# Strassen chunks of a two-layer decoder's MLP: six elementwise operations per chunk from VectorE to GpSimd, and a changed order of loads and VectorE work

**Trace summary.** One profiled execution on the slowest core, in us unless ns is written; L12 is line 12 of the kernel. 1 busy time (PEld: TensorE's weight loads), 2 busy tenths in 40 slices (PEclk: granted clock), 3 DMA queues, 4 the chain that ended last, 5 costly groups with the idle time before them and its releaser, 6 DMA issues.

```text
span 2175.9 us, 28332 instructions
## 1 busy us (share of the span) xinstructions
PE 2134.4 (98%) x9984; PEld 1733.5 (80%) x9984; DVE 1441.9 (66%) x2319; ACT 819.9 (38%) x1457; POOL 155.1 (7%) x201
## 2 busy tenths in 40 slices
PE   6999999999999999999999999999999999999998
PEld 5888888878888888888887866677888888888886
DVE  7424666678687687787778566767748658658656
ACT  4201454162234234234247356546222422422432
POOL 0000220010000000000010022321000000000004
PEclk9999999999999999999999999999999999999999
DMA  7444643304423323324222110211111021021021
GB/s 294 137 106 126 124 116 114 113 30 133 120 76 106 117 76 116 106 69 133 58 88 90 47 32 23 75 59 38 60 58 58 19 77 58 19 77 58 19 78 78
DMA packets 52433, 183.96 MB, mean 85 GB/s; under 512 B 7472, under 2 KB 7648, under 8 KB 52352
## 3 DMA queue, kind: packets, MB, share of 16 engines
q1 hardware_dynamic: 44640, 161.50, 23.0%
q0 software_dynamic: 4944, 16.96, 3.7%
q10 hardware_dynamic: 2768, 4.41, 0.5%
HBM read 174.43 MB, written 8.42 MB: 84 GB/s over the span
## 4 chain that ended last, share of the span: by engine, by line
PE 86%; DVE 6%; DMA 3%; ACT 2%; issue 2%; POOL 0%; SPq 0%; DVEq 0%; ACTq 0%
PE ps L2053 26%; PE ps L2055 26%; PE ps L2054 26%; DMA stage<-in_stream 2%; PE ps L2518 1%; PE ps L2548 1%; PE ps L2532 1%; PE ps L2156 1%; DVE wlo L1241 1%; ACT whi L742 1%; PE ps L2297 1%; PE ps L2282 1%; DMA early_place<-in_early 1%; PE ps L2286 1%; DVE ulo L1525 1%
## 5 line engine op out<-in xcount | busy, mean ns | idle before, releaser
L2053 PE MATMUL ps<-uhi,whi 128*128 128x512 f32 x1152 | 450.7, 391 | 3.7 <-DVE ulo L1525 1.4
L2054 PE MATMUL ps<-ulo,whi 128*128 128x512 f32 x1152 | 448.9, 390 | 0.0
L2055 PE MATMUL ps<-uhi,wlo 128*128 128x512 f32 x1152 | 448.8, 390 | 0.0
L2053 PE MATMUL ps<-whi,uhi 128*128 128x512 f32 x704 | 287.5, 408 | 2.4 <-ACT resid L1089 2.2
L2055 PE MATMUL ps<-whi,ulo 128*128 128x512 f32 x704 | 275.5, 391 | 0.0
L2054 PE MATMUL ps<-wlo,uhi 128*128 128x512 f32 x704 | 274.9, 391 | 0.0
L2053 PEld LDWEIGHTS ps<-uhi,whi 128*128 128x128 f32 x1152 | 216.5, 188 | 52.4 <-DVE wlo L1241 2.8
L2055 PEld LDWEIGHTS ps<-uhi,wlo 128*128 128x128 f32 x1152 | 216.3, 188 | 44.9
L2054 PEld LDWEIGHTS ps<-ulo,whi 128*128 128x128 f32 x1152 | 216.4, 188 | 44.5
L999 ACT ACTIVATE h_blocks<-ps 128x512 f32<-128x512 f32 x96 | 57.2, 596 | 515.3 <-PE ps L2055 515.3
L1735 DVE TENSOR_TENSOR resid<-ps,resid 128x512 f32<-128x512 f32 x336 | 217.5, 692 | 49.0 <-PE ps L2055 49.0
(11 more groups left out here) (300 smaller groups left out, 3328.6 us busy)
## 6 DMA issues: line engine op xcount, KB each, us to landing
stage<-in_stream SPq DMA_DIRECT2D x276, 512.0 KB, 3.6
aux<-in_early SPq DMA_DIRECT2D x8, 512.0 KB, 7.2
early_place<-in_early SPq DMA_DIRECT2D x8, 512.0 KB, 14.1
resid<-in_xt SPq DMA_DIRECT2D x8, 512.0 KB, 15.9
resid<-in_x POOLq DMA_DIRECT2D x8, 512.0 KB, 9.6
resid_dram<-resid ACTq DMA_DIRECT2D x8, 512.0 KB, 2.6
resid<-resid_dram POOLq DMA_DIRECT2D x8, 512.0 KB, 3.7
out<-resid SPq DMA_DIRECT2D x7, 512.0 KB, 2.7
```

The source lines that it names most:

```text
L2053: pe.matmul(dst, left_hi, right_hi, start=start, stop=False, skip_group_check=more)
L2054: pe.matmul(dst, left_hi, right_lo, start=False, stop=False, skip_group_check=more)
L2055: return pe.matmul(dst, left_lo, right_hi, start=False, stop=stop, skip_group_check=more)
```

**Timings so far.**

| | before |
|---|---|
| device time, median of 3 | 2178.61 us (2177.71 to 2180.14) |
| the profiled execution's own time / its span | 2177.71 us / 2175.9 us |
| granted TensorE clock, mean | 0.998 |
| busy over the span: PE, DVE, ACT, POOL | 98%, 66%, 38%, 7% |
| busy of the 83 us from 681 to 764: PE, DVE, ACT, POOL | 83.0, 62.1, 27.9, 0.0 us |
| busy of the 485 us from 1590 to 2075 (second MLP's loop): PE, DVE, ACT, POOL | 485, 315, 165, 0 us |
| distance of two groups of 24 matmuls (evacuations at 653.58 and 659.02) | 5.44 us |
| one operation on 128x1024 elements: DVE subtraction, ACT copy | 1.22 us, 1.05 us |

**Task.**

```python
D_MODEL, SEQ, D_FF = 1024, 1024, 4096          # all float32
mod = (cs @ ada_w[layer] + ada_b[layer])[:, None, :]
sh_m, sc_m, g_m, sh_f, sc_f, g_f = jnp.split(mod, N_MOD, axis=-1)
...
u = modulate(h, sh_f, sc_f)                     # u * (1 + scale) + shift
y = jnp.square(jax.nn.relu(u @ mlp_w_up[layer])) @ mlp_w_down[layer]
h = layer_norm(DEEPNORM_ALPHA * h + (1 + g_f) * y, ln_g[2 * layer + 1], ln_b[2 * layer + 1])
```

**Modification.** Per chunk, the sum `h_block(7)` (before in two halves) and five weight remainders (`low_by_pool`) are computed by GpSimd, with semaphores of their own; `h_block(8)` is one VectorE operation in place of two halves, between the additions of P7. VectorE's additions and remainders are reordered around them. In the stream of loads of the first MLP, vector block 2 now stands ahead of weight block 2, and vector block 3 ahead of weight block 3.

```diff
--- before.py
+++ after.py
@@ -161,11 +161,11 @@
     for c in range(CHUNKS):
         if c in SEVEN:
             w(*[W_MLP0 + 8 * c + j for j in SEVEN_LOADS[:4]])
-            ada(SC_KV + c, range(2))
+            ada(SC_KV + c, range(3))
             w(W_MLP0 + 8 * c + 2)
-            ada(SC_KV + c, range(2, 3))
+            ada(SC_KV + c, range(3, 4))
             w(W_MLP0 + 8 * c + 3)
-            ada(SC_KV + c, range(3, K))
+            ada(SC_KV + c, range(4, K))
             w(*[W_MLP0 + 8 * c + j for j in SEVEN_LOADS[6:]])
             continue
         w(*[W_MLP0 + 8 * c + j for j in CHUNK_LOADS])
@@ -443,9 +443,11 @@
         h_ready = sem("h_ready")
         h_squared = sem("h_squared")
         h_sums = sem("h_sums")
+        h_sums_by_pool = sem("h_sums_by_pool")
         h_low = sem("h_low")
         w_sums = sem("w_sums")
         w_low = sem("w_low")
+        w_low_by_pool = sem("w_low_by_pool")
         operand_hi = sem("operand_hi")
         rope_in = sem("rope_in")
         angle_ready = sem("angle_ready")
@@ -665,6 +667,24 @@
             for t in range(T):
                 norm_scale(0, t)
 
+            def seven_sums(q0, i):
+
+                pool.wait_ge(h_low, 8 * q0 + 3 + 8 * i)
+                pool.tensor_tensor(h_block(7), h_block(6), h_block(0), ALU.subtract).then_inc(h_sums_by_pool, 1)
+
+                def low_by_pool(n, hi, lo):
+
+                    pool.wait_ge(operand_hi, 15 * q0 + n + 15 * i)
+                    pool.tensor_tensor(w_part(lo), w_block(lo), fr(w_part(hi)), ALU.subtract).then_inc(w_low_by_pool, 1)
+
+                low_by_pool(7, 4, 2)
+                low_by_pool(9, 5, 0)
+                low_by_pool(11, 1, 7)
+                low_by_pool(13, 8, 6)
+                low_by_pool(15, 4, 3)
+
+            with pool.Fori(0, len(SEVEN)) as i:
+                seven_sums(0, i)
             for t in range(T):
                 norm_scale(1, t)
 
@@ -700,6 +720,8 @@
             load_rows(2)
             for t in range(T):
                 norm_scale(2, t)
+            with pool.Fori(0, len(SEVEN)) as i:
+                seven_sums(len(SEVEN), i)
             pool.wait_ge(h_written, 3 * T)
             pool.wait_ge(group_done, chunk_start(FIRST["mlp1"], CHUNKS - 1))
             load_rows(3)
@@ -1006,10 +1028,10 @@
                         act.wait_ge(w_sums, 4 * q0 + 4 + 4 * i)
                         high(w_part(4), w_block(5))
                         high(w_part(1), w_block(8))
-                        act.wait_ge(h_sums, 7 * q0 + 1 + 7 * i)
+                        act.wait_ge(h_sums, 4 * q0 + 1 + 4 * i)
                         high(h_part(4), h_block(5))
                     if u >= 6:
-                        act.wait_ge(h_sums, 7 * q0 + 2 + 3 * (u - 6) + 7 * i)
+                        act.wait_ge(h_sums, 4 * q0 + u - 4 + 4 * i)
                         high(h_part(2)[:, u - 6, :], h_block(3)[:, u - 6, :])
                 done("P7")
                 high(h_part(4), h_block(1))
@@ -1019,13 +1041,13 @@
                 up_weight(8)
                 up_weight(9)
                 done("P4")
-                act.wait_ge(h_sums, 7 * q0 + 6 + 7 * i)
+                act.wait_ge(h_sums_by_pool, q0 + 1 + i)
                 high(h_part(2), h_block(7))
                 high(w_part(1), w_block(7))
                 high(h_part(3), h_block(6))
                 high(w_part(8), w_block(6))
                 done("P2")
-                act.wait_ge(h_sums, 7 * q0 + 7 + 7 * i)
+                act.wait_ge(h_sums, 4 * q0 + 4 + 4 * i)
                 high(h_part(4), h_block(8))
                 high(w_part(4), w_block(3))
                 if with_ada:
@@ -1688,11 +1710,6 @@
 
                     v.tensor_tensor(w_block(dst), w_block(a), w_block(b), ALU.subtract).then_inc(w_sums, 1)
 
-                def weight_low(hi, lo, n):
-
-                    v.wait_ge(operand_hi, 15 * q0 + n + 15 * i)
-                    v.tensor_tensor(w_part(lo), w_block(lo), fr(w_part(hi)), ALU.subtract).then_inc(w_low, 1)
-
                 def low_of(hi, lo, n):
 
                     v.wait_ge(operand_hi, 15 * q0 + n + 15 * i)
@@ -1703,18 +1720,6 @@
                     v.wait_ge(h_squared, 8 * q0 + 7 + f + 8 * i)
                     v.tensor_tensor(h_block(6)[:, f, :], h_block(2)[:, f, :], h_block(3)[:, f, :],
                                     ALU.add).then_inc(h_sums, 1)
-
-                def second_sum(f):
-
-                    v.wait_ge(h_sums, 7 * q0 + 2 + 3 * f + 7 * i)
-                    v.tensor_tensor(h_block(7)[:, f, :], h_block(6)[:, f, :], h_block(0)[:, f, :],
-                                    ALU.subtract).then_inc(h_sums, 1)
-
-                def fourth_sum(f):
-
-                    v.wait_ge(h_sums, 7 * q0 + 3 + 3 * f + 7 * i)
-                    v.tensor_tensor(h_block(8)[:, f, :], h_block(1)[:, f, :], h_block(7)[:, f, :],
-                                    ALU.subtract).then_inc(h_sums, 1)
 
                 def half_low(f):
 
@@ -1744,50 +1749,46 @@
                 v.wait_ge(w_sums, 4 * q0 + 3 + 4 * i)
                 w_sum(8, 2, 7)
                 if with_ada:
-                    for k in range(2):
+                    for k in range(3):
                         vector(k)
                 up_low(2)
                 if with_ada:
-                    vector(2)
+                    vector(3)
                 up_low(3)
                 v.wait_ge(h_squared, 8 * q0 + 4 + 8 * i)
                 v.tensor_tensor(h_block(5), h_block(0), h_block(2), ALU.subtract).then_inc(h_sums, 1)
-                weight_low(4, 5, 1)
-                weight_low(1, 8, 2)
+                for n, hi, lo in ((1, 4, 5), (2, 1, 8)):
+                    v.wait_ge(operand_hi, 15 * q0 + n + 15 * i)
+                    v.tensor_tensor(w_part(lo), w_block(lo), fr(w_part(hi)), ALU.subtract).then_inc(w_low, 1)
                 low_of(4, 5, 3)
                 if with_ada:
-                    for k in range(3, K):
+                    for k in range(4, K):
                         vector(k)
                 half_sum(0)
                 half_low(0)
-                second_sum(0)
-                fourth_sum(0)
                 half_sum(1)
-                second_sum(1)
                 half_low(1)
-                fourth_sum(1)
-                add("P7", 0, 1, 2, 3)
-                v.wait_ge(h_sums, 7 * q0 + 7 + 7 * i)
+                add("P7", 0, 1, 2)
+                v.wait_ge(h_sums_by_pool, q0 + 1 + i)
+                v.tensor_tensor(h_block(8), h_block(1), h_block(7), ALU.subtract).then_inc(h_sums, 1)
+                add("P7", 3)
+                v.wait_ge(h_sums, 4 * q0 + 4 + 4 * i)
+                add("P4", 0)
                 low_of(4, 1, 6)
-                weight_low(4, 2, 7)
-                add("P4", 0, 1)
+                add("P4", 1, 2, 3)
                 low_of(5, 0, 8)
-                weight_low(5, 0, 9)
-                add("P4", 2, 3)
                 add("P2", 0, 1)
                 low_of(2, 7, 10)
-                weight_low(1, 7, 11)
                 add("P2", 2, 3)
                 add("P1", 0)
                 low_of(3, 6, 12)
-                weight_low(8, 6, 13)
-                add("P1", 1, 2, 3)
+                add("P1", 1)
+                up_low(8)
+                add("P1", 2, 3)
+                up_low(9)
+                add("P6", 0)
                 low_of(4, 8, 14)
-                weight_low(4, 3, 15)
-                add("P6", 0, 1, 2)
-                up_low(8)
-                add("P6", 3)
-                up_low(9)
+                add("P6", 1, 2, 3)
                 add("P5", 0, 1, 2, 3)
                 add("P3", 0, 1, 2)
                 if with_ada:
@@ -2423,31 +2424,31 @@
                                            more=not opens)
                         last.then_inc(group_done, 1)
 
-                pe.wait_ge(w_low, 7 * q0 + 1 + 7 * i)
+                pe.wait_ge(w_low, 2 * q0 + 1 + 2 * i)
                 pe.wait_ge(h_low, 8 * q0 + 1 + 8 * i)
                 if with_ada:
                     pe.wait_ge(sum_read, SUM_NUMBER[SC_KV] + 1 + i)
                 down("P7", (4, 5), (4, 5), True)
-                pe.wait_ge(w_low, 7 * q0 + 2 + 7 * i)
+                pe.wait_ge(w_low, 2 * q0 + 2 + 2 * i)
                 pe.wait_ge(h_low, 8 * q0 + 3 + 8 * i)
                 down("P4", (2, 3), (1, 8), False, after="P7")
-                pe.wait_ge(w_low, 7 * q0 + 3 + 7 * i)
+                pe.wait_ge(w_low_by_pool, 5 * q0 + 1 + 5 * i)
                 pe.wait_ge(h_low, 8 * q0 + 4 + 8 * i)
                 down("P2", (4, 1), (4, 2), True, after="P4")
-                pe.wait_ge(w_low, 7 * q0 + 4 + 7 * i)
+                pe.wait_ge(w_low_by_pool, 5 * q0 + 2 + 5 * i)
                 pe.wait_ge(h_low, 8 * q0 + 5 + 8 * i)
                 down("P1", (5, 0), (5, 0), True)
-                pe.wait_ge(w_low, 7 * q0 + 5 + 7 * i)
+                pe.wait_ge(w_low_by_pool, 5 * q0 + 3 + 5 * i)
                 pe.wait_ge(h_low, 8 * q0 + 6 + 8 * i)
```

(4 more changed lines are left out.)

**Effect.** The edit cost 0.94% of the run time.

| | before | after |
|---|---|---|
| device time, median | 2178.61 us | 2199.14 us (2197.61 to 2200.67, 5 runs) |
| ratio after / before | | 1.0094, 95% interval 1.0081 to 1.0108 |
| span of the profiled execution | 2175.9 us | 2196.9 us |
| busy over the span: PE, DVE, ACT, POOL | 98%, 66%, 38%, 7% | 98%, 65%, 37%, 17% |

A forecast was written before the change was run, and what follows sets the result against it. TensorE was taken to bound the twelve Strassen chunks. Load waits of 0.8 and 0.7 us less 0.2 at P4 made 1.3 us a chunk, 8 over six, of which 7 were taken: 2185.6 us, between 2179.0 and 2192.0.

The forecast's parts named there:

- P4's start: In each chunk, P4 no longer waits about 0.15 us for the evacuation of P7; counted as 0.2 us won.
- That TensorE bounds the chunks and gives nothing back: In the twelve Strassen chunks TensorE hardly waits, so work leaving VectorE frees no time by itself.
- The load order: First MLP: weight blocks 2 and 3 are requested later, so TensorE waits 0.8 and 0.7 us more per chunk.
- That GpSimd's work fits beside VectorE's: In the chunks, GpSimd's sum and remainders at 2.41 us each end before TensorE needs them, by 0.9 us at P2.
- 13 us of VectorE work per chunk: In each Strassen chunk, about 13 us of VectorE work goes to GpSimd.
- The other side: First MLP: block 2 lands 3.5 us after request, TensorE waits under 0.2 us: 2177.5 us; within 0.2% had chance 0.25.

**Why the prediction was wrong.**

**Main cause of the outcome.** The kernel took 20.5 us more for two causes of about the same size, neither of which needs the other. The new order of loads requests weight blocks 2 and 3 of each chunk of the first MLP one use later, which holds TensorE up by 9.8 us in six chunks; alone, in the kernel before, it cost 9.8 us (2189.23 against 2179.43 us). And GpSimd's weight remainders meet VectorE's remainders in SBUF, where one stands still while the other reads; with VectorE's order changed as well, the ones so delayed are those that P2 and P6 wait for, 7.0 + 3.6 us in twelve chunks (less 1.4 us won at P4's start). With the five remainders moved and VectorE's old order kept, the kernel took 2179.55 us, as before. With the loads' order put back and the rest changed, 9.7 us of cost remained (2189.13 us); with GpSimd's remainders replaced by memsets, which read nothing, and the rest changed, P2's and P6's waits vanished and the kernel took 2188.83 us.

**That TensorE bounds the chunks and gives nothing back: right.** The prediction said that work leaving VectorE frees no time by itself. Moving the five remainders to GpSimd, with no other change, left the time as it was (2179.55 against 2179.43 us).

**The load order: right in mechanism and nearly in size.** The prediction had weight block 2 requested one use later, as the second of two transfers in flight, which eats up the slack that TensorE had, and then block 3 as well: waits of 0.8 and 0.7 us at groups 4 and 5. Measured were 1.1 and 0.5 us per chunk, 9.8 us over six against 9; the landing, put at 4.4 us, took 4.6 in the chunk looked at.

**P4's start: right in size.** The prediction had it win 0.15 to 0.2 us a chunk; it won 1.4 us over the six chunks of the first MLP. The new order of loads alone won the same 1.4 us, and so did the rest of the change without it, so either is enough; with the five remainders alone moved, this start still lost 1.9 us.

**That GpSimd's work fits beside VectorE's: the step that failed.** The prediction gave GpSimd 2.41 us for a full tile, left VectorE's operations at their 1.22, and so put no cost on GpSimd's work. It compared GpSimd's end with TensorE's need (a margin of 0.9 us), and that comparison was sound: the first weight remainder ended at 1741.2 in a chunk of the second MLP where P2 could start at about 1742.0. What it left out is that the two engines' operations change each other's length. VectorE's remainder for P2 started at 1739.5 and at 1.22 us would have ended at 1740.7; it took 2.77 us and ended at 1742.3. The slack of this remainder the prediction did not look at. Before it was 2.9 us (over at 1722.9, P2's start at 1725.8). The new order puts the last sum of hidden blocks (`h_block(8)`), which waited 0.73 us for GpSimd's, and the first addition of P4 ahead of it, which left 1.2 us, and 1.55 us of standstill was more than that. The same happens at 1752.87, where an up weight's remainder of 2.81 us keeps an addition of P1 from freeing the bank for P6. Together 10.6 us, of a price of zero in the prediction.

The Trainium skill, "SBUF — State Buffer", section "Who interferes with whom", states this as a rule: a VectorE instruction with two SBUF inputs contends with a GpSimd instruction that reads SBUF, not with one that only writes it. Its section "SBUF: two separate sides" adds that whichever of the two starts first blocks the other for its whole length. The traces agree on each point they can show: VectorE's 1.22 became 2.77 us behind a running GpSimd subtraction, GpSimd's 0.2 became 1.24 behind a running VectorE one, additions with one input in PSUM kept their length beside GpSimd, and so did a remainder beside a memset.

**A figure of the prediction that was off.** It told of 13 us of VectorE work per chunk that moves. By the durations before, five remainders of 1.22 us and the sum in two halves of 0.69 are 7.5 us, and of these one chunk of the second MLP gave back 5.0 in stretches (2.77, 1.63, 2.23, 1.63 and 2.81 us in place of five times 1.22). The busy time of VectorE fell by only 22.6 us over the run (1441.9 to 1419.3), where twelve chunks of 7.5 are 90. The sum of the prediction did not use it, but it made the relief look larger than it was.

**The other side.** The prediction's strongest way to no change was that weight block 2, requested late, lands after 3.5 us; in the chunk looked at it took 4.6, and this didn't come about.

Open is about 1.4 us in stages that the change does not touch. The kernels with the order of loads put back, with it alone, and with the memset show the 0.6 us near 230 us as well, but the one with the remainders moved alone doesn't.

**What to carry to other kernels.**

Moving elementwise work with SBUF inputs from VectorE to GpSimd is not a move to a free engine: add the standstill to the operations that stay (up to the length of GpSimd's own, here 1.55 us on 1.22), and ask which of them stand last before a wait of the bounding engine. When an item of a shared ring of buffers moves back by one place, its request moves by a whole use, so compare that with the slack of its reader, even if no byte is added. And a move that leaves the order of the critical items alone can be free (here 2179.55 against 2179.43 us) where the same five operations, moved with a sixth and with a new order, cost 9.7 us, 0.5%.

**What the runs showed of the hardware.**

- A GpSimd subtraction on 128x1024 fp32 took 2.41 us alone and 3.4 when it started with 1.1 us of a VectorE remainder still ahead; VectorE's, 1.22 alone, took up to 2.81, then with 1.7 us of a GpSimd subtraction ahead. In the chunk of the second MLP from 1738 to 1756 us the excess was each time the part of the other's operation that lay ahead, less about 0.15 us, and the two engines took turns.
- A GpSimd memset of 128x1022 fp32 took 0.95 us, beside a VectorE remainder too.
- After a wait of TensorE the second matmul also comes 0.1 us late (0.33 us after the first, against 0.227), so that each short wait of TensorE costs 0.1 us more than itself: about 2.4 us of the 20.5 for P2 and P6 in twelve chunks.
